# Where the operands of the three-pass products start in SBUF

### What does this kernel compute?

```python
for i in range(2):
    x = x + 0.5 * swiglu(rms_norm(x, ffn1_norm[i]), ffn1_w_gate[i], ffn1_w_up[i], ffn1_w_down[i])   # width 2816
    proj = rms_norm(x, mix_norm[i]) @ w_in[i]         # z, xbc, dt, q, k, v
    ...                                               # convolution, chunked scan, dilated attention
    x = x + concatenate([y_ssd, y_att], -1) @ w_out[i]
    x = x + 0.5 * swiglu(rms_norm(x, ffn2_norm[i]), ffn2_w_gate[i], ffn2_w_up[i], ffn2_w_down[i])
...
u = modulate(rmsnorm(h, g_norm1), sh1, sc1);  h = h + ga1 * hybrid_mixer(u, ...)
u2 = modulate(rmsnorm(h, g_norm2), sh2, sc2); h = h + ga2 * hierarchical_moe(u2, ...)   # 32 experts, width 512
```

### Which lines change?

Five kinds of places move. `xraw` is followed by 80 unused floats, so that every later tile of the first block's arena, and `in_z`, a home of high halves, starts at a multiple of 512 bytes (counted from the first ring) where it started 192 bytes behind one. The rows of all six norms start 64 bytes behind such a multiple, where four started 192 bytes and two (the mixers') 320 bytes behind one. The gated product, the second block's rows and the low halves of the mixer's output go from 192 bytes to 64. `ring_low`, `ring_d_low`, `high_b`, `high_r` and the gathered rows `ue` stay where they were, at multiples of 512. No instruction is added or taken away; the views `hidh`, `hidl`, `xh`, `xl` that the experts and the mixer's output use follow their tiles.

```diff
-SHIFT_X = {0: 0, 1: 32, 2: 0, 3: 0, 4: 32, 5: 0}
-SHIFT_HID = {0: 0, 1: 0, 2: 0, 3: 0}
-SHIFT_U2 = 48
-Y_LOW = 48
+PERIOD = 128
+XRAW = -(-NX * (SEQ + CONV_K - 1) // PERIOD) * PERIOD
+SHIFT_X = {0: 16, 1: 16, 2: 16, 3: 16, 4: 16, 5: 16}
+SHIFT_HID = {0: 16, 1: 16, 2: 16, 3: 16}
+SHIFT_U2 = 16
+Y_LOW = 16
...
-        A_Z = 2 * 2 * SEQ + NT * D + LINES + NX * (SEQ + CONV_K - 1) + NX * SEQ
+        A_Z = 2 * 2 * SEQ + NT * D + LINES + XRAW + NX * SEQ
...
-        A_HID = A_HIGH + NX * (SEQ + CONV_K - 1) + NX * SEQ + 3 * NT * D
-        A_X = A_HIGH + NX * (SEQ + CONV_K - 1) + NX * SEQ + 4 * NT * D
+        A_HID = A_HIGH + XRAW + NX * SEQ + 3 * NT * D
+        A_X = A_HIGH + XRAW + NX * SEQ + 4 * NT * D
...
-        hidh, hidl = halves_of(hidhl, 0, 2)
+        hidh, hidl = hid_at[0]
...
-        xh, xl = halves_of(xhl, 0, KD)
+        xh, xl = rows_at[1]
...
         xraw = part([NX, SEQ + CONV_K - 1])
+        part([XRAW - NX * (SEQ + CONV_K - 1)])
```

### Where does the old version spend its time?

One profiled execution on the slowest core, in us unless ns is written; L12 is line 12 of the kernel. 1 busy time (PEld: TensorE's weight loads), 2 busy tenths in 40 slices (PEclk: granted clock), 3 DMA queues, 4 the chain that ended last, 5 costly groups with the idle time before them and its releaser, 6 DMA issues. The chain is left out here.

```text
span 2074.6 us, 37951 instructions
## 1 busy us (share of the span) xinstructions
PE 2039.4 (98%) x14911; PEld 1891.6 (91%) x14911; DVE 1695.1 (82%) x2106; ACT 1223.3 (59%) x1535; POOL 481.8 (23%) x254
## 2 busy tenths in 40 slices
PE   9999999999999999999999999999999999999997
PEld 9999999999999999999999999999877777777775
DVE  6787868668677887868667767998799999999998
ACT  5335565654334444565654336444478888888886
POOL 4994000007941992000008920000000000000000
PEclk9999999999999999999999999999999999999999
DMA  9775554257765774544257754445669999999994
GB/s 267 270 253 182 164 162 148 97 170 236 253 225 184 257 258 161 177 151 160 82 173 244 262 173 146 129 142 177 240 262 370 370 375 367 372 367 369 368 373 189
DMA packets 239229, 483.74 MB, mean 233 GB/s; under 512 B 10644, under 2 KB 179008, under 8 KB 222752
## 3 DMA queue, kind: packets, MB, share of 16 engines
q1 hardware_dynamic: 227168, 444.11, 61.1%
q0 software_dynamic: 11360, 37.21, 5.4%
q10 hardware_dynamic: 608, 1.12, 0.2%
HBM read 481.31 MB, written 1.09 MB: 233 GB/s over the span
## 5 line engine op out<-in xcount | busy, mean ns | idle before, releaser
L821 PE MATMUL misc<-xhl,ring_low 128*128 128x256 f32 x1568 | 437.3, 279 | 0.0
L820 PE MATMUL misc<-xhl,high_b 128*128 128x256 f32 x1376 | 384.9, 280 | 0.0
L822 PE MATMUL misc<-xhl,high_b 128*128 128x256 f32 x1376 | 383.7, 279 | 0.0
L821 PEld LDWEIGHTS misc<-xhl,ring_low 128*128 128x128 f32 x1568 | 294.7, 188 | 0.8
L3305 DVE TENSOR_TENSOR ring_low<-ring,high_b 128x2048 fp32r<-128x2048 f32 x128 | 287.0, 2283 | 0.6 <-issue 0.6
L2566 DVE TENSOR_TENSOR ring_low<-ring,high_b 128x2048 fp32r<-128x2048 f32 x92 | 252.2, 2780 | 12.6 <-ACT high_b L1919 12.3
L820 PEld LDWEIGHTS misc<-xhl,high_b 128*128 128x128 f32 x1376 | 259.5, 189 | 0.9
L822 PEld LDWEIGHTS misc<-xhl,high_b 128*128 128x128 f32 x1376 | 260.0, 189 | 0.0
L2279 ACT ACTIVATE high_b<-ring 128x2048 fp32r<-128x2048 f32 x124 | 235.7, 1914 | 34.1 <-DMA ring<-in_w_dram 33.3
L1807 POOL TENSOR_SCALAR arena<-arena,cact 128x1024 f32<-128x1024 f32 x56 | 223.3, 3987 | 5.7 <-DMA arena<-in_w_ada_dram 2.4
L1951 ACT ACTIVATE misc<-arena 128x256 f32<-128x256 f32 x66 | 25.7, 389 | 309.4 <-DVE arena L2618 309.4
(11 more groups left out here) (494 smaller groups left out, 5559.1 us busy)
## 6 DMA issues: line engine op xcount, KB each, us to landing
ring<-in_w_dram SPq DMA_DIRECT2D x128, 1024.0 KB, 7.7
ring<-in_w_in_dram SPq DMA_DIRECT2D x72, 1024.0 KB, 5.4
ring_d<-in_w_dram SPq DMA_DIRECT2D x128, 512.0 KB, 4.9
ring<-in_ffn_w_gate_dram SPq DMA_DIRECT2D x44, 1024.0 KB, 5.4
ring<-in_ffn_w_up_dram SPq DMA_DIRECT2D x44, 1024.0 KB, 9.0
ring_d<-in_ffn_w_down_dram SPq DMA_DIRECT2D x88, 512.0 KB, 7.0
arena<-in_w_ada_dram POOLq DMA_DIRECT2D x48, 512.0 KB, 4.9
ring<-in_w_out_dram SPq DMA_DIRECT2D x20, 1024.0 KB, 4.9
```

What stands on the lines that cost most here:

```text
L820: pe.matmul(dst, wh, ml, start=start, stop=False, **kw)
L821: pe.matmul(dst, wl, mh, start=False, stop=False, **kw)
L822: return pe.matmul(dst, wh, mh, start=False, stop=stop, **kw)
```

### How long did it take before?

| | |
|---|---|
| time, median of three runs | 2081.2 us (2078.85 to 2085.4) |
| span of the profiled execution | 2074.6 us |
| TensorE matmuls | 2039.4 us busy, 98%, 14911 instructions |
| TensorE weight loads | 1891.6 us busy, 91%, 14911 instructions |
| VectorE | 1695.1 us busy, 82% |
| ScalarE | 1223.3 us busy, 59% |
| GpSimd | 481.8 us busy, 23% |
| granted TensorE clock, mean | 0.996 |
| DMA, mean over the span | 233 GB/s |

### What did the forecast say?

TensorE was taken to set the time up to the experts, whose products wait for weights. Of 24 us for all slow stretches, some 13 us were expected, giving 2068 us, range 2036 to 2097 us.

### Faster or slower?

The edit cost 0.6% of the run time.

The change made the kernel slower: 2089.74 us, median of six runs (2088.68 to 2093.41), against 2076.72 us for the kernel before in the same comparison (2073.17 to 2085.4). The ratio is 1.006, with a 95% interval from 1.0042 to 1.0079. The profiled execution spans 2088.0 us, 13.4 us more than before. Of each kernel one execution was traced.

The account below looks back on a forecast made before the run.

Parts of the forecast that it names:

- a little over half of the slow stretches: Stretches before the experts: the common distance of 64 bytes brings some 13 us of the possible 24 us.
- The two paces: Products of 256 columns before the experts: one matmul starts every 116.6 ns or every 112.1 ns, at full granted clock.
- the 24 us for all slow stretches: About 700 us before the experts run at 223 to 227 matmuls per 26 us; all at 232 would give 24 us.
- The step that failed: Products before the experts: one common distance of 64 bytes may hold them in the better pattern, some 13 us gained.
- Its picture of the slow pace: Three-pass products: loading stationary weights and reading moving rows seem to get into each other's way; no size of its own.
- The other side: Fast stretches before the experts: 64 bytes holds products in the slow pattern, 12.5 us lost, about 2094 us; slower 0.28.
- all 350 us at the fast pace: Before the experts: roughly 350 us now at the fast level would lose 12.5 us if the slow pattern holds.
- The experts: set to nothing: Experts, from about 1510 us: products wait for weights at 392 GB/s, DMA 97% busy; gated product's new place gives nothing.

### Why was the prediction wrong?

**What was forecast.** 2068 us, 13 us faster, from two paces seen in the trace of before. The forecast supposed that a common distance of 64 bytes would bring a little over half of the slow stretches to the higher pace; no row stood behind that share. Measured: 2089.74 us, 0.6% slower than the 2076.72 us of the kernel before in the same comparison.

**The main cause.** The 64 bytes. With the operands at 64 bytes alone, the other tiles left where they were, the kernel took 2091.33 us, 1.0058 times the kernel before (1.004 to 1.0076). With the tiles at multiples of 512 alone and the operands at their old distances it took 2080.65 us, 0.9994 times (0.9981 to 1.0008). The times show that; where in the kernel the loss falls differs between traces with equal places. In the profiled pair it is the last FFN, 4.86 us, the second block's mixer, 4.39 us, and the experts, 1.68 us; the second and third FFN add 0.14 us there, but 4.1 to 4.2 us in three other traces in which their operands stood at 64 bytes too. Only the second block's share follows the place in every trace: its products with moving rows show 87 or 88 matmuls in 10 us at 64 bytes in five traces and 90 or 91 at 192 in three, and the 2.4 us that its full-clock part lost were gone with these rows alone back at 192. The last FFN's loss came also without the change: with the operands at their old distances and only the other tiles moved, that FFN took 4.05 us more than in the trace before.

**The two paces: right.** Products of 256 columns in the FFNs and in the second block go at one of two steady paces, 113.3 or 117.8 ns from start to start, at a granted clock of 1.00 (120 ns with the gated product moving from a multiple of 512), and much of the change's effect is which of them a stretch gets. The forecast's 112.1 and 116.6 ns came from counts that take in matmuls already running at a window's start, and are 1% too quick; the distance between the paces, 4%, and with it the 24 us for all slow stretches, is the same.

**The step that failed: that 64 bytes would move slow stretches to the fast pace.** The first FFN shows 223 matmuls in 26 us before and after, and the second and third FFN together are 0.14 us longer in the profiled pair. What moved went mostly the other way: the last FFN's gate and up products went from 113.3 to 117.8 ns, and the second block's products with moving rows from 91 to 87 in 10 us. The clearest stretch that became fast is short: where the second block's rows stand still under 256 moving columns, 36 starts went from 4.24 to 4.08 us, less than 1 us for its 192 products. The trace of before held the hint: rows at 192 and at 320 bytes both showed the slow pace, and rows at 192 both paces, so nothing in it said that another distance would be better. The prediction took a variable that had not shown any effect and gave it one, in the hoped direction. Its picture of the slow pace, a load of stationary weights and a read of moving rows in each other's way, was put to no test: the runs show that places change the pace, not by what.

**The other side: right in kind.** The prediction named, as the strongest way to be slower, that the new distance holds products in the slow pace, with 12.5 us and 2094 us. The medians differ by 13.02 us. That the sizes agree is partly luck: the sum priced all 350 us at the fast pace as lost, while in the profiled pair the second and third FFN kept their fast stretches (231 against 232 matmuls in a window of 26 us), and the two mixers, the half clock and the experts, which were not in the sum, made up for it.

**The experts: set to nothing, 1.7 us longer, cause open.** They were said to wait for weights, so that the gated product's new place gives nothing. It stands still there under 512 moving columns, and its products did become slower: one shows 407 and 395 ns at 64 bytes, 405 and 392 ns at 192, and nine in a row in the last FFN take 2.10 us against 2.06, 233 against 229 ns each. But the experts' gate and up products give most of it back: those with the high part of the weights show 396 ns with the gated product at 64 bytes and 398 or 399 with it at 192. The stage was 1.7 to 1.9 us longer than before in the four traces with the gated product at 64, yet 3.15 us longer in one with it back at 192, which has 3.4 us more at half clock, and 0.17 us shorter in another. So the gated product's place is not shown to be what the stage lost.

**What else was in the 13 us.** The two mixers of the first block lost about 1.1 us each, and of that the 64 bytes alone show nothing (0.14 and 0.09 us less than before). Early in the second block the changed kernel's trace has a second stretch of 3.4 us at half clock that the trace before lacks; across it the lag grows by 1.6 us. Of the eight kernels traced five have it, one of them with the second block's rows at 192 bytes, and one with them at 64 has not, so it does not follow their place.

**What stays open.** What puts a stretch on one pace where its places allow both. With the last FFN's rows at 64 bytes its gate and up products went at 117.8 ns in all five traces that have them there. At 192 bytes they went at 113.3 ns in one trace, at both in turn from chunk to chunk in another, where the gated product stood at 64, and at 117.8 ns in a third, where all these operands had the distances of before. The second and third FFN have fast stretches in three traces: before, changed, and with only the other tiles moved. Each holds through hundreds of products and ends at a gap of 0.5 to 0.7 us between starts, in which a down product waits for VectorE to make the low half of its weights; the slow pace follows. In the trace of before, in the third FFN:

```profile
771.91 0.35 PE L820 MATMUL acc<-hidhl,high_r 128*128 128x256 f32 x1 [0.25 <-DVE ring_d_low L2572]
```

That such a wait or the products just ahead choose the pace fits, and so does a fast pace that outruns the making of the weights; neither was tried. Nor is it known how often each kernel takes which pace. In one comparison 23 executions of the kernel before spread from 2066.25 to 2083.54 us, more than the effect; in another, six with the 64 bytes alone lay between 2088.95 and 2091.8 us. It fits that 192 bytes leave both paces open and 64 bytes leave mostly the slow one.

### What carries over to other kernels?

When a stream of matmuls shows two steady paces at a full clock, count its starts per window in several stages and check whether the place of the operands separates the two before moving them; here equal places showed both, and that was a reason to forecast little. One trace of a kernel is then one draw: look at the spread of its times, and at other traces with the same places, before a stage's difference is put down to the change. Judge a placement by the role of the operand: a block that stands still and the same block as a moving operand can want different places. When kernels issue the same matmuls in the same order, look up the same matmul in both traces; that shows which stage lost what, and also how much differs where nothing was edited.

### What did the runs show of the hardware?

- In the FFNs, matmuls with their own load of stationary weights and 256 moving columns start every 113.3 or 117.8 ns over long stretches at a granted clock of 1.00; with the gated product moving from a multiple of 512 it was 120 ns. The Trainium skill, page "TensorE: Matmul & The Clock Gate", section "Back-to-back issue gap", says that in a stream of weight loads and matmuls both set the spacing, and gives N / 2.4 + 2.5 for a single gap; for 256 columns that is an estimate of about 109 ns. The traces' two paces stand 4 and 9 ns above that estimate.
- The place of an operand in SBUF changes the pace, and differently by role. The gated product standing still under 512 moving columns: 229 ns each at 192 bytes behind a multiple of 512, 233 ns at 64. The same tile moving, 256 columns, in the first FFN: 120 ns each at a multiple of 512 and 117.8 ns at 64. With the gated product at 192 and the rows at 64 they went at 113.3 ns, 12 starts in 1.36 us; this is that run's timeline.

```profile
109.73 0.28 PE L825 MATMUL acc<-hidhl,high_r 128*128 128x256 f32 x1
...
111.09 0.28 PE L825 MATMUL acc<-hidhl,high_r 128*128 128x256 f32 x1
```

- In the kernel before, gated product and rows both stood at 192, and the same down products of the first FFN went at the slow pace. What else is in the stream counts, not the place of one operand alone.
- The second block's rows, in all eight kernels traced: moving, they are quicker from 192 bytes (90 or 91 matmuls in 10 us against 87 or 88); standing still under 256 moving columns, quicker from 64 (36 starts in 4.08 or 4.09 us against 4.24).
